# Neighbourhood attention with negated biased scores, and its first two bias tables loaded one stage earlier

### Which function is being tuned?

```python
q = split(rmsnorm(z[..., :D].reshape(B, L, H, dh), q_g) * (dh ** -0.5))
k = split(rmsnorm(z[..., D:2 * D].reshape(B, L, H, dh), k_g))
...
    s = jnp.einsum('bhqd,bhrqwd->bhqrw', q_i, k_win).astype(jnp.float32)
    bias = rpb[:, dr_idx][:, :, dc_idx]
    s = s + jnp.transpose(bias, (0, 2, 1, 3)).astype(jnp.float32)[None]
    pr = jax.nn.softmax(s.reshape(B, H, GRID_W, kh * kw), axis=-1).reshape(B, H, GRID_W, kh, kw)
    return jnp.einsum('bhqrw,bhrqwd->bhqd', pr.astype(v.dtype), v_win)
```

### Which lines change?

The bias tables' buffers and their semaphores now live around both stages, and the loads of the first two are issued by `head_norms`, on SyncE, at its start. The instruction that adds the bias now stores the negated sum and takes the minimum of it, in place of the sum and its maximum. The exponential reads these with a scale of -1 and takes that minimum as its bias directly. The instruction that negated the two maxima, and the wait ahead of it, are gone, and each head's exponential now waits for its own head's bias instruction alone. The statistics tile is two columns narrower, and the stage has three semaphores fewer.

```diff
@@ -686,7 +686,7 @@
     return ins
 
 
-def head_norms(K, parts, fold=False):
+def head_norms(K, parts, fold=False, load=None):
 
     nc = K.nc
     items = [(src, g, m) for m, (tiles, g) in enumerate(parts) for src in tiles]
@@ -703,6 +703,8 @@
 
         @block.sync
         def _(sp):
+            if load is not None:
+                load(sp)
             K.ring.feed(sp, 0)
 
         @block.scalar
@@ -2780,7 +2782,12 @@
     return a.rearrange("p (r c) -> p c r", c=GRID_W)
 
 
-def near_attention(K, q, k, v, pairs=8):
+def load_bias(K, sp, table, landed, p):
+
+    sp.dma_start(table[:, p % 2], K.dram["na_bias"][p].rearrange("q (c a k) -> q c a k", c=2, a=2)).then_inc(landed[p % 2], 16)
+
+
+def near_attention(K, q, k, v, table, landed, pairs=8):
 
 
 
@@ -2793,22 +2800,18 @@
     with ExitStack() as ctx:
         prob = K.sbuf(ctx, "probs", [P, 4, 2, W])
         probT = K.sbuf(ctx, "probs_t", [P, 2, TT, 2, 2, P])
-        st = K.sbuf(ctx, "softmax_stats", [P, 4, 8])
-        table = K.sbuf(ctx, "bias_tables", [P, 2, 2, 2, W])
-        (block, (scores, dlink, biased, nmax_ready, exp_done, prob_ready, turned, turned_kept, out_ready, out_kept,
-                 landed0, landed1)) = ctx.enter_context(stage(
-                     nc, "scores_ready", "dve_link", "scores_biased", "neg_max_ready", "exp_done", "probs_ready",
-                     "probs_turned", "turned_kept", "output_ready", "output_kept", "bias_landed0", "bias_landed1"))
-        MAX, NMAX, SUM, INV = (slice(2 * i, 2 * i + 2) for i in range(4))
+        st = K.sbuf(ctx, "softmax_stats", [P, 4, 6])
+        block, (scores, dlink, biased, exp_done, prob_ready, turned, turned_kept, out_ready, out_kept) = ctx.enter_context(
+            stage(nc, "scores_ready", "dve_link", "scores_biased", "exp_done", "probs_ready", "probs_turned", "turned_kept",
+                  "output_ready", "output_kept"))
+        SUM, INV = (slice(2 * i, 2 * i + 2) for i in (1, 2))
 
         @block.sync
         def _(sp):
             K.ring.feed(sp, 0)
-            for p in range(pairs):
-                if p >= 2:
-                    sp.wait_ge(biased, 2 * TT * (p - 1))
-                sp.dma_start(table[:, p % 2], K.dram["na_bias"][p].rearrange("q (c a k) -> q c a k", c=2, a=2))\
-                    .then_inc((landed0, landed1)[p % 2], 16)
+            for p in range(2, pairs):
+                sp.wait_ge(biased, 2 * TT * (p - 1))
+                load_bias(K, sp, table, landed, p)
 
         @block.tensor
         def _(pe):
@@ -2864,15 +2867,13 @@
                 b = j % 4
                 p, qt = divmod(j, TT)
                 dve.wait_ge(scores, j + 1)
-                dve.wait_ge((landed0, landed1)[p % 2], 16 * (p // 2 + 1))
+                dve.wait_ge(landed[p % 2], 16 * (p // 2 + 1))
                 if j >= 4:
                     dve.wait_ge(turned, j - 3)
                 for a in range(2):
                     dve.tensor_tensor_reduce(out=prob[:, b, a, :], in0=K.psum[:, 2 * (j % 2) + a, 0:W],
-                                             in1=table[:, p % 2, qt // (TT - 1), a, :], scale=1.0, scalar=-3.0e38,
-                                             op0=ALU.add, op1=ALU.max, accum_out=st[:, b, a:a + 1]).then_inc(biased, 1)
-                dve.wait_ge(biased, 2 * (j + 1))
-                dve.tensor_scalar(st[:, b, NMAX], st[:, b, MAX], -1.0, None, ALU.mult).then_inc(nmax_ready, 1)
+                                             in1=table[:, p % 2, qt // (TT - 1), a, :], scale=-1.0, scalar=3.0e38,
+                                             op0=ALU.add, op1=ALU.min, accum_out=st[:, b, a:a + 1]).then_inc(biased, 1)
 
             def keep(p):
                 dve.wait_ge(out_ready, p + 1)
@@ -2888,7 +2889,7 @@
                 dve.wait_ge(exp_done, 2 * (j + 1))
                 link(dve.reciprocal(st[:, b, INV], st[:, b, SUM]))
                 for a in range(2):
-                    dve.tensor_scalar(prob[:, b, a, :], prob[:, b, a, :], st[:, b, 6 + a:7 + a], None, ALU.mult)\
+                    dve.tensor_scalar(prob[:, b, a, :], prob[:, b, a, :], st[:, b, 4 + a:5 + a], None, ALU.mult)\
                         .then_inc(prob_ready, 1)
                 if j + 2 < n:
                     row_max(j + 2)
@@ -2900,10 +2901,10 @@
         def _(act):
             def exponential(j):
                 b = j % 4
-                act.wait_ge(nmax_ready, j + 1)
                 for a in range(2):
-                    act.activation(prob[:, b, a, :], prob[:, b, a, :], ACT.Exp, bias=st[:, b, 2 + a:3 + a],
-                                   accum_out=st[:, b, 4 + a:5 + a]).then_inc(exp_done, 1)
+                    act.wait_ge(biased, 2 * j + a + 1)
+                    act.activation(prob[:, b, a, :], prob[:, b, a, :], ACT.Exp, bias=st[:, b, a:a + 1], scale=-1.0,
+                                   accum_out=st[:, b, 2 + a:3 + a]).then_inc(exp_done, 1)
 
             def copy(j):
                 p, qt = divmod(j, TT)
@@ -2922,9 +2923,16 @@
 
 def neighbourhood(K, q, k, v):
 
-    head_norms(K, [([a[:, t, :] for t in range(KT)], K.cols(g, 0, 1)) for a, g in ((q, "na_q_g_2"), (k, "na_k_g_2"))],
-               fold=True)
-    near_attention(K, q, k, v)
+    with ExitStack() as ctx:
+        table = K.sbuf(ctx, "bias_tables", [P, 2, 2, 2, 2 * P])
+        landed = [ctx.enter_context(K.nc.semaphore(f"bias_landed{i}")) for i in range(2)]
+
+        def first_tables(sp):
+            for p in range(2):
+                load_bias(K, sp, table, landed, p)
+        head_norms(K, [([a[:, t, :] for t in range(KT)], K.cols(g, 0, 1)) for a, g in ((q, "na_q_g_2"), (k, "na_k_g_2"))],
+                   fold=True, load=first_tables)
+        near_attention(K, q, k, v, table, landed)
 
 
 def second_block(K):
```

### What does the profiler show before the change?

The page is one execution under the profiler, slowest core; times in us unless marked ns, Lnnn a source line. Parts: engine busy times, 40 slices in busy tenths (PEclk is TensorE's granted clock), DMA queues, the critical chain, the costliest instruction groups (busy, mean ns, idle before and its releaser), DMA issues. The chain is left out here.

```text
span 3678.0 us, 55848 instructions
## 1 busy us (share of the span) xinstructions
PE 3372.5 (92%) x23890; PEld 2352.6 (64%) x23890; DVE 1822.3 (50%) x2870; ACT 1106.6 (30%) x1843; POOL 249.2 (7%) x204
## 2 busy tenths in 40 slices
PE   7889789999888987999989788879999999899999
PEld 6577543332667753333258688747888878588887
DVE  3655433222466533232254766565765462866645
ACT  3543300000345330000032433213433432643333
POOL 1011000000101100000020222201000110010001
PEclk9999899999989998999999899979999999999999
DMA  5031279999402216999942000012222221132222
GB/s 216 12 115 69 94 303 428 427 428 428 192 35 98 86 70 284 427 428 427 428 186 103 3 3 3 3 43 75 100 107 86 98 92 69 54 113 92 92 81 80
DMA packets 49814, 595.85 MB, mean 162 GB/s; under 512 B 5376, under 2 KB 7680, under 8 KB 14080
## 3 DMA queue, kind: packets, MB, share of 16 engines
q1 hardware_dynamic: 49568, 592.29, 39.9%
HBM read 590.17 MB, written 2.10 MB: 161 GB/s over the span
## 5 line engine op out<-in xcount | busy, mean ns | idle before, releaser
L601 PE MATMUL psum<-source_hi,weights_hi 128*128 128x512 f32 (+1 forms) x2352 | 918.8, 391 | 63.7 <-DVE weights_lo L502 55.9
L601 PE MATMUL psum<-source_lo,weights_hi 128*128 128x512 f32 (+1 forms) x2352 | 910.0, 387 | 0.0
L601 PE MATMUL psum<-source_hi,weights_lo 128*128 128x512 f32 (+1 forms) x2352 | 909.5, 387 | 0.0
L601 PEld LDWEIGHTS psum<-source_hi,weights_hi 128*128 128x128 f32 x2352 | 447.6, 190 | 160.9 <-DVE weights_lo L502 67.0
L601 PEld LDWEIGHTS psum<-source_lo,weights_hi 128*128 128x128 f32 x2352 | 448.3, 191 | 89.6 <-issue 2.6
L601 PEld LDWEIGHTS psum<-source_hi,weights_lo 128*128 128x128 f32 x2352 | 447.7, 190 | 89.1
L502 DVE TENSOR_TENSOR weights_lo<-weight_ring,weights_hi 128x1024 fp32r<-128x1024 f32 (+4 forms) x286 | 337.9, 1187 | 301.3 <-ACT weights_hi L455 300.4
L455 ACT CAST weights_hi<-weight_ring 128x1024 fp32r<-128x1024 f32 (+4 forms) x286 | 286.4, 1009 | 664.9 <-PE psum L601 654.9
L1640 DVE TENSOR_TENSOR x<-psum,x 128x512 f32<-128x512 f32 x256 | 164.1, 684 | 202.6 <-PE psum L1520 202.6
L1487 PE MATMUL psum<-weight_ring_first,branches 128*64 128x512 f32 x1024 | 232.9, 597 | 7.9 <-DMA weight_ring_first<-in_w_gate 4.2
L1487 PE MATMUL psum<-weight_ring,branches 128*64 128x512 f32 x1024 | 232.9, 597 | 7.5 <-DMA weight_ring<-in_w_gate 4.0
(11 more groups left out here) (372 smaller groups left out, 4418.8 us busy)
## 6 DMA issues: line engine op xcount, KB each, us to landing
lent_weights<-in_w_down SPq DMA_DIRECT2D x64, 2048.0 KB, 17.2
weight_ring_first<-in_w_gate SPq DMA_DIRECT2D x32, 2048.0 KB, 17.0
weight_ring<-in_w_up SPq DMA_DIRECT2D x32, 2048.0 KB, 18.2
weight_ring<-in_w_gate SPq DMA_DIRECT2D x32, 2048.0 KB, 16.8
weight_ring_first<-in_w_up SPq DMA_DIRECT2D x32, 2048.0 KB, 18.1
weight_ring<-in_ffn_w_up SPq DMA_DIRECT2D x22, 2048.0 KB, 7.9
weight_ring<-in_ffn_w_down SPq DMA_DIRECT2D x8, 2048.0 KB, 7.8
weight_ring<-in_mix_w_in SPq DMA_DIRECT2D x6, 2048.0 KB, 8.2
```

Source lines behind the costliest of these rows:

```text
L601: ins = pe.matmul(ps, a, b, start=k == 0 and q == 0, stop=k == job.rows // P - 1 and q == 2)
```

### What were the times without the change?

| what | value |
|---|---|
| median of 3 runs | 3681.37 us (3678.91 to 3681.38) |
| the profiled execution: its time, its span | 3679.55 us, 3678.0 us |
| mean granted TensorE clock, share of full speed | 0.962 |
| busy, whole span: TensorE, VectorE, ScalarE, GpSimd | 92%, 50%, 30%, 7% |
| neighbourhood attention: first matmul, last bias instruction starts | 3133.82 us, 3200.4 us |
| 3140 to 3200 us: TensorE, VectorE, ScalarE busy | 54.96, 52.61, 46.26 us |
| a bias table's DMA, issue to landing, min, median, max | 3.5, 3.6, 4.5 us |

### What was expected?

TensorE was taken to bound the attention stage's steady part, with everything behind the stage serial. The terms 3.9 + 2.9 + 1.2 = 8.0 us gave 3673.6 us, with a range of 3670.5 to 3677.5 us.

### Faster or slower?

Run time stayed within half a per cent, down by 0.26%.

The changed kernel takes 3671.38 us (median of 9 runs, 3669.41 to 3674.62), against 3681.37 us of the kernel before in as many (3678.48 to 3685.80). The medians differ by 9.99 us. The ratio is 0.9974, with a 95% interval of 0.9964 to 0.9984: faster by 9.6 us, with an interval of 5.9 to 13.3 us. The spans of the two profiled executions differ by 8.3 us (3678.0 and 3669.7 us).

A forecast was written before the change was run, and what follows sets the result against it.

The forecast's parts named there:

- Step 1: Attention stage's start: without the wait for the first bias table, the first exponential starts at about 3135.1, not 3138.98, saving 3.9 us.
- Step 2: TensorE's clock after the stage's start: some 7 us at the lower clock; 2.9 us return if shorter idle no longer drops it.
- Step 3: Attention steps with an output copy, where VectorE holds TensorE: the missing negation saves 0.17 us in each of seven, 1.2 us.
- The way to be slower: Bias instruction takes twice its 0.42 us, VectorE bounds all 32 steps: 16 us lost against 8 won, about 3689 us; slower: chance 0.03.

### Why was the prediction right?

**The main cause.** The changed kernel is 9.6 us faster, and 7.83 us of this lie in the attention stage, from its first score matmul to the next stage's first cast. The attention stage no longer starts with a wait for its first bias table, and that wait also had lowered TensorE's clock. With the loads moved alone, the stage became 5.85 us shorter, of 7.83 us with the whole change. This splits in two. When the wait was filled with spare matmuls in the old kernel and the table came as late as before, the clock stayed at 1.00 and the stage became 2.39 us shorter: that is the clock's part in this pair of executions. The other 3.46 us are the wait itself (67.04 us with the loads moved against 70.50 us with the wait only filled). The minimum in place of the negated maximum gives the last 1.98 us (67.04 against 65.06). Each length is read from one execution; that of the changed kernel was 65.06 and 65.01 us in two.

**Step 1, the start: the first exponential 3.9 us earlier.** It held: 5.16 us after the first score became 1.26 us. As predicted, the exponential's function table became the last thing to come, loaded at 3135.69 with the exponential starting at 3135.71. With the loads moved and the negation kept, it started after 1.75 us, so 0.49 of the 3.9 us belong to the negation and to the wait for both heads. The prediction had put all 3.9 us down to the table. The loads cost nothing where they now run: the stage ahead took 27.71 us from its first squares to the attention's first score in both kernels. The Trainium skill ("ScalarE: Activation LUTs", "What ACT_TABLE_LOAD costs") gives about 1283 ns for the load and 1380 ns more of drain for each switch. The load's duration agrees with the trace, 1.28 us. Behind the load no drain shows, as the exponential started 0.02 us after its end; ahead of it ScalarE had been idle for 9.97 us, in which one could have passed unseen. So here only the 1.28 us count.

**Step 2, the clock: 2.9 us back if it no longer falls.** The mechanism was right and the size a little high. The clock stayed at 1.00 through the attention stage in all four profiled executions without the idle wait. In the kernel before TensorE stood idle from 3134.95 us, the clock fell at about 3136.9, and it stayed low for 10.3 us. The prediction made 2.9 us of some 7 us at the low clock. The stage measured 2.39 us. For the first 3.8 us of the low stretch, until the first transposes at 3140.71, the table, VectorE and ScalarE set the pace: with the wait filled and the clock at 1.00, the first exponential came no sooner (5.22 against 5.16 us after the first score). What was gained lies in the three steps behind, in which TensorE's work at the low clock took about 1.7 times as long, and not twice. Eight matmuls with v, kernel before at the low clock and kernel after at the full one:

```profile
3143.96 1.12 PE L2843 MATMUL psum<-probs_t,second_block_tiles 128*64 128x128 f32 x8
```

```profile
3139.49 0.66 PE L2846 MATMUL psum<-probs_t,second_block_tiles 128*64 128x128 f32 x8
```

The cost is also not a constant: in another execution of the kernel before the clock was low for 6.9 us and the length 72.05 us, 1.55 us over the length with the wait filled. The Trainium skill ("TensorE: Matmul & The Clock Gate", "Terms") puts the penalty at about the throttled time times one half at this ratio; for 10.3 us that is an estimate of 5.2 us. The trace shows less than half of that, and the measurement decides.

**Step 3, the negation: 1.2 us, as seven steps with an output copy by 0.17 us each.** The mechanism held, that it pays only where VectorE holds TensorE. The count and the size were too small. In a step without the copy TensorE sets the pace (1.81 us with and without the negation), and VectorE only gained slack. In six steps the copy follows a bias instruction; there it starts 0.19 us earlier, and the step takes 2.41 us in place of 2.60. The seventh copy follows none and gains nothing. But VectorE holds TensorE in two more steps, and each of them became 0.19 us shorter: from the first transposes to the second (1.41 us, against 1.60 with the loads moved and the negation kept), and near the end (1.51 against 1.70). That is 8 x 0.19 = 1.52 us. With the 0.49 us at the start it is 2.01 us, against 1.98 measured by the two lengths (67.04 and 65.06 us).

**The way to be slower, a dearer bias instruction.** It didn't come: 421 ns at the median with the minimum and a scale of -1, and 420 ns with the maximum.

**The sum.** Forecast were 3.9 + 2.9 + 1.2 = 8.0 us. The stage gave 3.90 + 2.39 + 1.52 = 7.81 us by the same terms, and 7.83 us as measured. That these lie so close is in part luck: the clock's term was 0.5 us too large and the negation's 0.3 us too small, and the clock's term depends on the execution. In a second pair of executions the stage gave 7.04 us (72.05 against 65.01 us).

**The time.** 3673.6 us were forecast, within 3670.5 to 3677.5, and 3671.38 measured. The stage's 7.83 us lie within the interval of the measured 9.6 us (5.9 to 13.3 us), and nothing here says where the rest comes from. The spans of the first pair differ by 8.3 us. These hold 1.1 us from a shorter low-clock stretch behind the attention, which the second pair doesn't show, less 0.6 us by which the attention's first score came later. That delay was there before the loads of the first two tables were issued, so it isn't their cost.

### What carries over to other kernels?

A load that the first instruction of a stage needs can be issued one stage earlier where the queue is idle there and a buffer can be had. Look for it as an engine's single long wait on a DMA right after a stage border. Price such a wait twice, once as the wait and once by the granted clock of the microseconds behind it. Read the second price from how long the same steps take at the low and at the full clock, and not by halving everything. Work taken off an engine that has slack in most steps pays only in those steps where the bounding engine waits for it, so count those steps.

### What did the runs show of the hardware that I had not expected?

- How long TensorE's clock stays low differs between executions of the same program. At the attention stage's start it was 10.3 and 6.9 us in two executions of the kernel before. Behind the attention it was 3.4 and 6.9 us in two of the kernel after, with the same 4.3 us of idle time ahead. The parts of the trace around them moved by 0.8 us with that (lengths of 72.89 and 72.05 us; 50.84 and 51.59 us for the first 216 matmuls behind the attention).
- Filling a wait with matmuls that nobody reads made the stage 2.39 us shorter, though they took 3.70 us of TensorE. The whole kernel's ratio, 0.9992 (0.9983 to 1.0002), is too coarse to show it; the stage's length in the trace does.
- The place of the attention stage within the span varied from 3132.02 to 3141.16 us over seven profiled executions, though the code ahead of it is the same but for two DMA issues. So a difference of 2 us can be read in this kernel from one stage's own border to the next, and not from positions in the span.
